# Depthwise taps of five channel tiles on TensorE, in passes of 32 rows

## What was changed

Tile 3 moves from VectorE to TensorE, which now has five tiles. Each of them is cut into four groups of 32 channels, and the positions into four phases. A group's `conv_u` rows are read directly, every fourth position from `t` on, against weights of 32 rows x 128 columns (32 channels x 4 phases) out of the band; 34 shifts `t` of 128 columns add up in PSUM. The four groups of a tile take turns at each shift, on four different sets of 32 rows and into four banks. GpSimd makes the bands in SBUF, as the product of the taps and a small identity; the band in DRAM, its transfers and the `u2` copies go away. ScalarE copies the results out with the bias added, 32 partitions and 128 positions at a time; VectorE takes half of the last tile. VectorE adds seven tiles up before the mean matmul, so two mean matmuls are left of eight.

```diff
-DVE_TILES = [0, 1, 2, 3]
-PE_TILES = [4, 5, 6, 7]
-PHASES = 2
+DVE_TILES = [0, 1, 2]
+PE_TILES = [3, 4, 5, 6, 7]
+PHASES = 4
+CH = P // PHASES
+SHIFTS = TAPS + PHASES - 1
+BAND_COLS = (SHIFTS + PHASES - 1) * CH
+BAND_AT = (PHASES - 1) * CH
+PHASE_SEQ = SEQ // PHASES
+ACT_GROUPS = 2
...
+        CONV = ((4, 5, 6, 7), (0, 1, 2, 3))
...
# GpSimd
+            for tile, m in enumerate(PE_TILES):
+                pool.tensor_tensor(band[tile][:, BAND_AT:BAND_AT + TAPS * CH].rearrange("p (t c) -> p t c", c=CH),
+                                   p("dw_w", m * TAPS, TAPS).rearrange("p (t c) -> p t c", c=1).broadcast_to([P, TAPS, CH]),
+                                   taken.rearrange("p (t c) -> p t c", t=1).broadcast_to([P, TAPS, CH]),
+                                   ALU.mult).then_inc(band_made, 1)
...
# ScalarE
+            for tile, m in enumerate(PE_TILES):
+                for g in range(ACT_GROUPS if tile == len(PE_TILES) - 1 else PHASES):
+                    rows = slice(g * CH, (g + 1) * CH)
+                    act.wait_ge(band_used, PHASES * tile + g + 1)
+                    for e in range(PHASES):
+                        got = act.activation(conv_c[rows, m, e:SEQ:PHASES],
+                                             bank[CONV[tile % 2][g]][(PHASES - 1 - e) * CH:(PHASES - e) * CH, 0:PHASE_SEQ],
+                                             ACT.Identity, bias=p("dw_b", m)[rows, :])
+                    got.then_inc(band_out, 1)
+                if tile in (0, 1):
+                    split_weights(KT + tile, tile)
...
# VectorE
+            convolve(len(taps))
             split_weights(KT, 0)
...
             split_weights(KT + 1, 1)
-            convolve(len(taps))
+            dve.wait_ge(c_done, len(DVE_TILES))
+            for n in range(KT - 2):
+                if n:
+                    dve.wait_ge(conv_summed, n)
+                if n + 1 in PE_TILES:
+                    dve.wait_ge(band_out, PHASES * (n + 2 - PE_TILES[0]))
+                dve.tensor_tensor(sq_sum, sq_sum if n else conv_c[:, 0, :], conv_c[:, n + 1, :], ALU.add).then_inc(conv_summed, 1)
...
# TensorE
-            for n in range(BANDS):
...
-                for o in range(OFFSETS):
-                    got = pe.matmul(bank[CONV[n % len(CONV)]][:, 0:HALF_SEQ], band_home(n)[:, o * P:(o + 1) * P],
-                                    u2[:, n, o:o + HALF_SEQ], start=o == 0, stop=o == OFFSETS - 1, skip_group_check=True)
...
+            for tile, m in enumerate(PE_TILES):
+                pe.wait_ge(c_u, m + 1)
+                pe.wait_ge(band_made, tile + 1)
+                if tile == 1:
                     pe.wait_ge(banks_free, RING + KT)
...
+                if tile >= 2:
+                    pe.wait_ge(band_out, PHASES * (tile - 1))
+                for t in range(SHIFTS):
+                    for g in range(PHASES):
+                        rows = slice(g * CH, (g + 1) * CH)
+                        got = pe.matmul(bank[CONV[tile % 2][g]][:, 0:PHASE_SEQ], band[tile][rows, t * CH:t * CH + P],
+                                        conv_u[rows, m, t:t + PHASES * (PHASE_SEQ - 1) + 1:PHASES],
+                                        start=t == 0, stop=t == SHIFTS - 1, skip_group_check=True)
+                        if t == SHIFTS - 1:
+                            got.then_inc(band_used, 1)
+            pe.wait_ge(band_out, PHASES * (len(PE_TILES) - 1))
+            pe.wait_ge(conv_summed, KT - 2)
+            mean(sq_sum, start=True)
+            pe.wait_ge(band_out, PHASES * (len(PE_TILES) - 1) + ACT_GROUPS)
+            pe.wait_ge(tail_out, PHASES - ACT_GROUPS)
+            mean(conv_c[:, PE_TILES[-1], :], stop=True).then_inc(mean_mm, 1)
```

More of the change, by code:

```diff
@@ L238, in trunk @@
         half = small[:, 56:57]
-        dw_b_sum = small[:, 57:58]
-        dw_b_mean = small[:, 58:59]
         stat = small[:, 60:76]
@@ L256, in trunk @@
         conv_u, at = put("conv_u", conv_area, [P, KT, CP])
-        u2, at = put("u2", at, [P, BANDS, PHASE_COLS])
+        band_u, at = put("band_u", at, [P, 3, BAND_COLS])
         assert at <= area
@@ L262, in trunk @@
         ln_sq, at = put("ln_sq", at, [P, 2, SEQ])
-        band_sb, at = put("band_sb", at, [P, 2 * SLOT])
-        zeros = band_sb[:, 2 * SLOT - BAND:2 * SLOT]
+        band_sb, at = put("band_sb", at, [P, 2, BAND_COLS])
+        band = [band_u[:, n, :] for n in range(3)] + [band_sb[:, n, :] for n in range(2)]
+        taken, at = put("taken", at, [P, CH])
         neg_mean = conv_a[:, 0, :]
@@ L283, in trunk @@
         bank = [ctx.enter_context(nc.psum_tensor(f"bank{n}", [P, SEQ], F32)) for n in range(8)]
[L284 to L287, removed]
+        CONV = ((4, 5, 6, 7), (0, 1, 2, 3))
+        MEAN = 0
+        VAR = 1
         NORM = 7
@@ L332, in trunk @@
         c_done = sem("c_done")
[L333 to L336, removed]
+        taken_set = sem("taken_set")
+        band_edges = sem("band_edges")
+        band_made = sem("band_made")
         band_used = sem("band_used")
         band_out = sem("band_out")
-        u_split = sem("u_split")
-        bias_summed = sem("bias_summed")
-        bias_mm = sem("bias_mm")
+        tail_out = sem("tail_out")
+        conv_summed = sem("conv_summed")
         mean_mm = sem("mean_mm")
@@ L388, in trunk @@
         SQ = XG
[L391 to L398, removed]
         block = ctx.enter_context(nc.Block())
@@ L413, in _ @@
             sp.dma_start(lam_in, lambdas).then_inc(lam_in_sem, 16)
[L414 to L455, removed]
+            for n in range(RING, KT + RING):
+                sp.wait_ge(w_lo_done, n - RING + 1)
+                sp.dma_start(w_raw[:, n % RING, :], stream[:, STARTS[n]:STARTS[n + 1]]).then_inc(w_in[n % RING], 16)
@@ L499, in _ @@
             pool.wait_ge(const_ready, 4)
-            pool.memset(zeros, 0.0).then_inc(zeros_set, 1)
+            for bands in (band_u, band_sb):
+                pool.memset(bands[:, :, 0:BAND_AT], 0.0).then_inc(band_edges, 1)
+                pool.memset(bands[:, :, BAND_AT + TAPS * CH:BAND_COLS], 0.0).then_inc(band_edges, 1)
+            pool.wait_ge(par_rest, 16)
+            pool.wait_ge(taken_set, 1)
+            for tile, m in enumerate(PE_TILES):
[3 more added lines that the diff above has]
+                                   ALU.mult).then_inc(band_made, 1)
             def sum_squares(stage):
@@ L615, in _ @@
                 act.wait_ge(c_u, m + 1)
[L616 to L624, removed]
+                if m in DVE_TILES:
                     act.activation(conv_c[:, m, :], conv_u[:, m, 0:SEQ], ACT.Identity, bias=p("dw_b", m),
                                    scale=p("dw_w", m * TAPS)).then_inc(c_tap, 1)
-            for n in range(BANDS):
[L629 to L636, removed]
+            for tile, m in enumerate(PE_TILES):
[9 more added lines that the diff above has]
+                    split_weights(KT + tile, tile)
             fetch_table(ACT.Sqrt)
@@ L856, in _ @@
             dve.sem_inc(dve_const, 1)
+            dve.wait_ge(const_ready, 4)
+            dve.tensor_reduce(taken, ident.rearrange("p (b c) -> p c b", c=CH), AX_X, ALU.add).then_inc(taken_set, 1)
             def first_weights(signal, cols):
@@ L948, in _ @@
             convolve(4)
-            dve.tensor_reduce(dw_b_sum, p("dw_b", PE_TILES[0], len(PE_TILES)), AX_X, ALU.add).then_inc(bias_summed, 1)
             dve.wait_ge(lam_in_sem, 16)
@@ L954, in _ @@
             own.mark(dve.tensor_scalar(gsub, p("subln_g"), 1.0 - LAM_INIT, None, ALU.mult))
-            convolve(16)
+            convolve(len(taps))
             split_weights(KT, 0)
-            dve.wait_ge(bias_mm, 1)
-            own.mark(dve.tensor_scalar(dw_b_mean, bank[BIAS][:, 0:1], -1.0 / D, None, ALU.mult))
-            convolve(12)
             split_weights(KT + 1, 1)
-            convolve(len(taps))
+            dve.wait_ge(c_done, len(DVE_TILES))
[5 more added lines that the diff above has]
+                dve.tensor_tensor(sq_sum, sq_sum if n else conv_c[:, 0, :], conv_c[:, n + 1, :], ALU.add).then_inc(conv_summed, 1)
@@ new lines, in _ @@
+            for g in range(ACT_GROUPS, PHASES):
+                rows = slice(g * CH, (g + 1) * CH)
+                tile, m = len(PE_TILES) - 1, PE_TILES[-1]
+                dve.wait_ge(band_used, PHASES * tile + g + 1)
+                for e in range(PHASES):
+                    got = dve.tensor_scalar(conv_c[rows, m, e:SEQ:PHASES],
+                                            bank[CONV[tile % 2][g]][(PHASES - 1 - e) * CH:(PHASES - e) * CH, 0:PHASE_SEQ],
+                                            p("dw_b", m)[rows, :], None, ALU.add)
+                got.then_inc(tail_out, 1)
@@ L963, in _ @@
             dve.wait_ge(mean_mm, 1)
-            dve.wait_ge(c_done, len(DVE_TILES))
-            dve.wait_ge(band_out, BANDS)
-            own.wait(own.mark(dve.tensor_scalar(neg_mean, bank[NORM][:, :], -1.0 / D, dw_b_mean, ALU.mult, ALU.add)))
+            dve.wait_ge(tail_out, PHASES - ACT_GROUPS)
```

(40 more changed lines are left out.)

## What the kernel has to compute

```python
def causal_depthwise_conv(u, w, b):          # w: (31, 1024)
    y = lax.conv_general_dilated(u, w.reshape(width, 1, c), window_strides=(1,),
        padding=[(width - 1, 0)], ..., feature_group_count=c)
    return y + b

def conformer_conv_module(x, ...):
    h = rms_norm(x, norm_g)
    u = h @ pw1_w + pw1_b
    u = u[..., :D_MODEL] * jax.nn.sigmoid(u[..., D_MODEL:])
    u = causal_depthwise_conv(u, dw_w, dw_b)      # 31 taps for each channel
    u = jax.nn.silu(layer_norm(u, ln_g, ln_b))    # mean and variance over the 1,024 channels
    return x + u @ pw2_w + pw2_b
```

## Baseline

| | before |
|---|---|
| time, median of 3 runs | 1216.79 us (1215.31 to 1217.24) |
| time of the profiled execution | 1215.45 us |
| its span | 1213.4 us |
| TensorE matmul busy | 1189.2 us (98%) |
| VectorE busy | 799.3 us (66%) |
| ScalarE busy | 506.5 us (42%) |
| GpSimd busy | 62.8 us (5%) |
| mean granted TensorE clock | 0.994 |

### Its profile

How to read it: one execution, slowest core, us unless ns; L and a number is a source line. 1 busy time by engine, 2 the same in 40 slices (tenths; PEclk the granted TensorE clock), 3 DMA queues, 4 the chain that set the end, 5 groups by cost and what they waited for, 6 DMA issues and landing times.

```text
span 1213.4 us, 16270 instructions
## 1 busy us (share of the span) xinstructions
PE 1189.2 (98%) x6026; PEld 998.8 (82%) x6026; DVE 799.3 (66%) x1099; ACT 506.5 (42%) x814; POOL 62.8 (5%) x76
## 2 busy tenths in 40 slices
PE   8999969999999999999999999998999999999998
PEld 7888838888888888887999999886788888888887
DVE  6998945577527763576667787876677446753763
ACT  6332245444314341334656666555443224421441
POOL 1000001100000000001222021200000000000000
PEclk9999989999999999999999999999999999999999
DMA  8555711222323223222322211221233323332222
GB/s 291 152 115 123 200 43 38 102 100 78 131 73 104 93 85 119 86 86 87 105 70 70 70 51 56 76 99 35 70 104 103 105 70 104 104 104 76 97 78 95
DMA packets 34613, 116.75 MB, mean 96 GB/s; under 512 B 18304, under 2 KB 18432, under 8 KB 21888
## 3 DMA queue, kind: packets, MB, share of 16 engines
q1 hardware_dynamic: 34560, 116.03, 30.3%
HBM read 109.60 MB, written 6.49 MB: 96 GB/s over the span
## 4 chain that ended last, share of the span: by engine, by line
PE 90%; DVE 5%; ACT 3%; issue 1%; DMA 1%; POOL 0%; SPq 0%; POOLq 0%; DVEq 0%; ACTq 0%
PE bank L1239 71%; PE bank L1396 8%; PE bank L1312 5%; PE bank L1446 1%; PE bank L1430 1%; DVE w_lo L838 1%; PE bank L1333 1%; ACT prob L792 1%; PE bank L1303 1%; DVE small L1163 1%; PE bank L1278 1%; DVE dT_lo L1155 1%; DMA w_raw<-stream 1%; PE bank L1415 0%; DVE w_lo L830 0%
## 5 line engine op out<-in xcount | busy, mean ns | idle before, releaser
L1239 PE MATMUL bank<-xg_hi,w_hi 128*128 128x512 f32 x832 | 326.7, 393 | 1.9 <-DVE xg_lo L846 1.9
L1239 PE MATMUL bank<-xg_hi,w_lo 128*128 128x512 f32 x832 | 323.8, 389 | 0.0
L1239 PE MATMUL bank<-xg_lo,w_hi 128*128 128x512 f32 x832 | 323.8, 389 | 0.0
L555 ACT ACTIVATE w_hi<-w_raw 128x2048 fp32r<-128x2048 f32 x79 | 150.6, 1907 | 149.1 <-PE bank L1239 147.1
L830 DVE TENSOR_TENSOR w_lo<-w_raw,w_hi 128x2048 fp32r<-128x2048 f32 x79 | 182.8, 2313 | 31.0 <-ACT w_hi L555 31.0
L1239 PEld LDWEIGHTS bank<-xg_hi,w_hi 128*128 128x128 f32 x832 | 156.2, 188 | 36.4 <-DVE xg_lo L846 2.3
L1239 PE MATMUL bank<-act_hi,w_hi 128*128 128x512 f32 x448 | 177.4, 396 | 7.5 <-DVE act_lo L983 7.2
L707 ACT ACTIVATE ffn_t<-ffn_u,par 128x512 f32<-128x512 f32 x88 | 72.0, 818 | 268.7 <-DVE ffn_u L1053 268.7
L1239 PEld LDWEIGHTS bank<-xg_lo,w_hi 128*128 128x128 f32 x832 | 156.2, 188 | 33.6 <-issue 1.7
L1239 PEld LDWEIGHTS bank<-xg_hi,w_lo 128*128 128x128 f32 x832 | 156.2, 188 | 32.6
L1239 PE MATMUL bank<-act_hi,w_lo 128*128 128x512 f32 x448 | 175.4, 392 | 0.0
(11 more groups left out here) (159 smaller groups left out, 1420.0 us busy)
## 6 DMA issues: line engine op xcount, KB each, us to landing
w_raw<-stream SPq DMA_DIRECT2D x87, 1024.0 KB, 4.9
band_sb<-band SPq DMA_DIRECT2D x12, 512.0 KB, 6.8
w_raw<-stream SPq DMA_DIRECT2D x8, 768.0 KB, 4.2
band<-band_sb SPq DMA_DIRECT2D x4, 1056.0 KB, 12.3
x<-x_t SPq DMA_DIRECT2D x8, 256.0 KB, 6.5
w_raw<-band SPq DMA_DIRECT2D x4, 512.0 KB, 6.6
out_t<-x SPq DMA_DIRECT2D x8, 256.0 KB, 2.0
w_raw<-stream SPq DMA_DIRECT2D x2, 512.0 KB, 5.0
```

The source lines that it names most:

```text
L555: act.activation(w_hi[:, j, :], w_raw[:, j, :], ACT.Copy).then_inc(w_hi_done, 1)
L1239: got = pe.matmul(out, weights(w, j, k, m), v[:, k, :], start=(k == first and s == 0), stop=(k == last and s == 2), skip_group_check=True)
```

## Expected

TensorE was taken to bound the kernel at the convolution: 37 to 44 us of taps plus a tail of about 4 us would end the mean near 145 us, saving 16 us, hence 1,201 us, range 1,193 to 1,235.

## Measured

Change in run time: +2.5%.

The kernel became slower: 1245.77 us against 1216.15 us in runs side by side, a ratio of 1.0248 (95% interval 1.0233 to 1.0262), about 30 us.

A forecast was written before the change was run, and what follows sets the result against it.

The forecast's parts named there:

- TensorE bounds the kernel at the convolution: Convolution up to the last mean matmul: 61.75 us without a gap, 99.87 to 161.62 us, all TensorE.
- taking taps off VectorE saves nothing by itself: Convolution on VectorE: 30 taps leaving it, about 22 us, save nothing alone; VectorE only ends near 130 us.
- Matmuls on four different groups of 32 rows run at once: Convolution taps on TensorE: four row groups at once, 340 steps of 0.11 to 0.13 us for five tiles.
- A record of 128 columns takes 0.108 us, so 340 steps make 37 to 44 us: Taps on TensorE: 0.108 us a record, from 0.216 us at 256 columns; five tiles take 37 to 44 us.
- The bands on GpSimd stay hidden: Early in the first projection: GpSimd makes bands of 992 elements, about 2.6 us each, at no cost in time.
- The copies take about 5 us a tile and stay hidden: Copies of the convolution's results: 16 a tile, about 5 us, hidden.
- the 145 us of the forecast: End of the mean after the convolution: near 145 us instead of 161.6, 16 us saved.
- A tail of about 4 us: After the taps: the last group's copies by ScalarE and VectorE and one mean matmul, together about 4 us.
- The way to a slower end (1,232 us): Taps on TensorE: strict program order, only neighbouring groups overlap; 73 us plus tail, 15 us late; slower had chance 0.33.

## Afterwards

### Why the prediction was wrong

The forecast was 1,201 us, faster; the kernel took 1,245.8 us. The main cause is that TensorE reads the moving operand of the new matmuls at every fourth float32 position, and that this read runs at half rate. The 34 shifts of five tiles took 77.8 us, where the forecast had 37 to 44. When VectorE laid the positions side by side and the result stayed the same, a tile's shifts took 7.7 to 7.9 us at the full clock instead of 15.5, and the kernel 1212.37 us against 1216.41 us before: a gain of 0.3% instead of a loss of 2.5%. With every position streamed twice the shifts took 154.2 us: the stream sets the time, not the weight loads.

- *TensorE bounds the kernel at the convolution.* Right: it stood in the chain of waits there before and after. VectorE's last tap ended at 131.5 us, as forecast (near 130), and is not in the chain; that taking taps off VectorE saves nothing by itself was not tried alone. The stage itself was read 0.6 us too short: it began at 99.23 us, not at 99.87, where the view began, and took 62.39 us, not 61.75.
- *Matmuls on four different groups of 32 rows run at once.* Right: four records start within 20 ns. With neighbouring positions, four take 0.111 us.
- *A record of 128 columns takes 0.108 us, so 340 steps make 37 to 44 us.* This step failed. The 0.108 us was scaled from a matmul whose moving operand lay side by side (the copy `u2`, which the change takes away), and applied to one that steps by 16 bytes. Four records took 0.227 us. The copy into `u2` had looked like work to be saved; it also gave TensorE neighbouring positions to read, at 0.216 us for 256 columns.
- *The bands on GpSimd stay hidden.* This step failed too. Their length was about right (2.1 to 3.9 us each, forecast 2.6), and nobody waited for a band. But they ran in the start-up, when VectorE makes the sums of squares for the first norm: an addition there took up to 2.35 us instead of 0.69, because the two engines took turns, and the taps began at 109.1 us instead of 99.2. Of these 9.9 us, 7.0 are the wait for the additions and 2.9 come behind it, with TensorE at a granted clock of 0.50 from 30 to 36 us. With the bands filled by memset and no multiplication the taps began at 99.1 us and the kernel took 1237.0 us, 1.9% over the kernel before instead of 2.5%; added to the layout with neighbouring positions, this brought 7.9 us. The Trainium skill says in "SBUF — State Buffer", section "Who interferes with whom", that a VectorE instruction with two SBUF inputs contends with a GpSimd instruction that reads SBUF, not with one that only writes it. The traces agree on both halves: a split on VectorE that ran beside GpSimd's memset from 6.40 to 7.49 us took the usual 1.23 us.
- *The copies take about 5 us a tile and stay hidden.* The mechanism held after the change, but only because the taps were slow; the term was mis-sized. A copy took 0.48 us, not 0.3, so 16 take 7.7 us. Once the taps took 7.9 us a tile, ScalarE was the limit: with neighbouring positions and filled bands together the mean ended at 150.6 us, not at the 145 us of the forecast, and the kernel took 1204.5 us, not 1,201.
- *A tail of about 4 us.* It was 6.05 us (186.92 to 192.97): eight copies of 0.48 us and a mean matmul of 2.09 us. The matmul followed a wait of 2.94 us and ran at a granted clock of 0.50, which is 1.2 GHz; two records of the same shape had taken 1.13 us at 186.8 us, at 1.00.
- *The way to a slower end (1,232 us): matmuls in program order, only neighbouring groups at once, 73 us.* The 73 us came near the 77.8 measured by luck, the mechanism did not occur: all four groups start together, and with neighbouring positions the same order of records took 0.111 us for four.

What is not settled: why a copy of 32 x 128 takes longer than one of 64 x 256 took. It writes every fourth position where the other wrote every second one, and adds a bias; neither was tried alone.

### What to carry to other kernels

Price a matmul by a record that reads its operand the same way: a duration of neighbouring columns says nothing of a stream that steps. An engine off the critical path costs something when it takes turns with one that is on it, as GpSimd's multiplications did here with VectorE's additions (0.69 us became 2.35), so for new work on GpSimd look at what VectorE does in that very stretch, not at the shares of the whole. When four row groups make the taps faster, the copies out of PSUM can be the next limit (here 8.0 us a tile against 7.9 us of taps), and have to be priced in the same sum.

### What the runs showed of the hardware

- A float32 moving operand with a step of four positions (16 bytes) streams at half rate: 0.227 us for four records of 128 columns, 0.111 us with neighbouring positions, 0.453 us at 256 columns. The Trainium skill says in "SBUF — State Buffer", section "Door 1: The DMA port swizzle", that SBUF has lines of 16 bytes, that two hits on a line are needed for full bandwidth, and that an access to a new line pays a penalty. The trace agrees as far as it goes, and gives the price here, a factor of two (0.227 us against 0.111); that the lines are the reason is not shown, as steps of 8 bytes were not tried.
- Four row groups of 32 run at once without loss: four records on 32 rows each come every 0.111 us, loads included, as one record of 128 rows and 128 columns did in the warm-up at the full clock (0.11 us).
- VectorE's instructions with two SBUF inputs and GpSimd's multiplications took turns: additions of 0.69 us took 2.16 to 2.35 us, about as long as one multiplication beside them, and each ended 0.55 us after it. Beside GpSimd's memset a split on VectorE took the usual 1.23 us.
- VectorE's write of a tile by phase (four rows of 136 positions in turn) took 1.1 to 1.2 us instead of 0.745 us.
